# Three of four prompt tiles' experts: from gathered table rows to one dense pass over the table

## The chip, the cores and the metric

The kernel runs on one core of one Trainium2 chip. The metric is device time in microseconds (us) of one execution; lower is better. A core has TensorE (PE, matrix multiply; its weight loads are shown as PEld), VectorE (DVE), ScalarE (ACT), GpSimd (POOL) and SyncE (SP). POOL and SP issue the DMAs of this kernel.

## What is computed

One layer of a decoder over 512 prompt tokens (four tiles of 128) and 32 sample tokens: an input projection, two token mixers (an attention with compressed, selected and window branches, and an mLSTM), an output projection with layer norm, and then the PEER layer, the part that matters here, again with a residual and a layer norm:

```python
def one(xb):                                   # xb: 128 tokens x 1024
    q = (xb @ w_pq).reshape(PEER_BLOCK, PEER_HEADS, 2, PEER_QDIM // 2)
    s = jnp.einsum('phcd,hckd->phck', q, sub_keys).astype(jnp.float32)
    ts, ti = lax.top_k(s, PEER_TOPK)
    cand = ts[:, :, 0, :, None] + ts[:, :, 1, None, :]
    cidx = ti[:, :, 0, :, None] * N_KEYS + ti[:, :, 1, None, :]
    fs, fpos = lax.top_k(cand.reshape(PEER_BLOCK, PEER_HEADS, -1), PEER_TOPK)
    eidx = jnp.take_along_axis(cidx.reshape(PEER_BLOCK, PEER_HEADS, -1), fpos, axis=-1)
    g = jax.nn.softmax(fs, axis=-1)
    u = u_tab[eidx]
    v = v_tab[eidx]
    a = jax.nn.gelu(jnp.einsum('pd,phkd->phk', xb, u).astype(jnp.float32), approximate=False)
    return jnp.einsum('phk,phkd->pd', (g * a).astype(v.dtype), v)
```

There are 128 x 128 = 16384 experts. Expert number i * 128 + j has one row of 1024 numbers in `u_tab` and one in `v_tab`; the kernel holds them side by side in one table `uv` of 8 KB rows (134 MB). A token uses 8 heads x 16 = 128 of them ("slots"). All arithmetic is float32.

## The kernel before

All buffers are slices of one SBUF tensor, `arena`; the eight PSUM banks are `PB[0..7]`. Each engine's program is written out by hand, in the order in which it runs, with semaphores between engines; there is no scheduler. The phases, with times of the profile:

* 0 to 773 us: input projection, mLSTM, the prompt's attention, output projection and first layer norm. Not touched by the change.
* From 773 us, `query(t)` for the four prompt tiles t = 0..3: PE transposes the tile (8 transposes), makes the PEER queries (128 products of 128 columns) and the 16 sets of sub-key scores. `retrieve(t)` on DVE finds the 16 best of each set, then the 16 best sums of each head, then (L1469 to L1473) the indices, and last the gate weights `gw`, for which it needs an exponential of ACT (`gate_exp`). It hands on `eidx_u[:, t, :]`, the 128 expert numbers of each token. It raises `s_idx`. Tiles 0 to 2 are retrieved one after the other; the retrieval of tile 3 is the first of the "pieces" below.
* From 949 us to the end, the gathered experts, in iterations of 8 slots: POOL (L677) issues for each slot one indirect DMA that brings 128 table rows, one per token (1 MB), into one of 8 ring buffers `uv[r]`. DVE (`dot_rows`, L1635) multiplies the u half of each with the tokens and sums to one dot product per token. ACT applies Gelu (L1304), DVE multiplies with the gates (L1645). Of each four slots, two are summed by DVE into `acc_v` (`weigh_rows`, L1652); for the other two ACT makes a diagonal matrix of the weights (L1309) and PE multiplies it with the v half (two products of 512 columns each, L696), summing in PB[0] and PB[1]. A ring buffer is free for the next gather once PE or DVE has used it. There are 64 iterations for the four prompt tiles and 4 for the sample (whose 32 tokens x 128 slots are folded to 128 rows x 32 slots): 544 gathers.
* The "pieces": all work of the sample's attention is cut into pieces on PE, ACT and DVE, and after iteration j each engine does `pieces_at(j)` of them, by a table `AFTER` made from weights: the compression of 16 chunks of each cached K and V (8 steps, each with 32 transposes and 32 products of 508 columns), two rounds G of attention over the cache, then output projection, layer norm, queries and retrieval of the sample, whose own 4 iterations come last. Their chunks of 1 MB come by indirect DMAs of POOL (`load_chunk`, L654) in a ring of two; the weights come from SP.
* When a tile's 16 iterations are done, a layer norm (`layer_norm`, L1408 to L1420) and the store of its output.

Of the kernel before, what the change touches and what calls it, by code (L numbers as in the profile page):

```python
# [22 lines left out]
P = 128  # L23
D = 1024
# [24 lines left out]
QB = P // NS  # L49
INW = 3360  # L50
# [7 lines left out]
def const_layout():  # L58

    at, out = 0, {}  # L60
    for name, n in (("ident", 128), ("ident4", 32), ("grp", 128), ("winm", 4), ("newm", 64), ("iota", 16), ("pm8", 1),
                    ("seltok", 256), ("seltokT", 64), ("hind", 8), ("ones", 1), ("forced", NSEL), ("eps", 1),

                    ("cos", TILES * 32), ("sin", TILES * 32), ("tri", 128), ("sblk", 128), ("hb", 32),
                    ("selh", 512), ("caus", 128), ("cvalid", PT * PBLK), ("cadd", PT * PBLK)):
        out[name] = (at, n)
        at += n
    return out, at
# [5 lines left out]
def const_array():  # L74
# [46 lines left out]
    put("pm8", (p % 8)[:, None])  # L121
    put("hind", (n * NG + g)[:, None] == np.arange(NH)[None, :])
# [12 lines left out]
def program(nc, i, o):  # L135

    ctx = ExitStack()
    with ctx:
# [214 lines left out]
        ring_at = mid + 10986  # L353
# [18 lines left out]
        p6 = Place(ring_at - 8 * 128 - 24)  # L372
# [3 lines left out]
        diag = [p6.take(128) for _ in range(NR)]  # L376
        uv = [p6.take(2 * D) for _ in range(NR)]

# [12 lines left out]
        pm = Place(mid, ring_at - 8 * 128 - 24)  # L391
# [20 lines left out]
        pv_s = Place(mid + 8192, ring_at - 8 * 128 - 24)  # L412
# [5 lines left out]
        s_pg = sem("pages_loaded")  # L418
# [63 lines left out]
        s_free = sem("ring_quarters_multiplied")  # L482
        s_vf = sem("ring_rows_added")
        s_uv = [sem(f"expert_rows_loaded{k}") for k in range(NR)]
# [3 lines left out]
        s_dg = sem("diagonals_done")  # L488
        s_y = sem("experts_summed")
        s_fin = sem("y_done")  # L490

# [17 lines left out]
        K0, PER_STEP, PER_G = 7, 6, 11  # L509
# [7 lines left out]

        GATHERS = [SLOTS] * PT + [SLOTS // QB]
        IT0 = [sum(GATHERS[:t]) // NR for t in range(TILES)]
        N_IT = IT0[PT]  # L520


        AFTER = [int((sum(WEIGHT[:k]) + WEIGHT[k] / 2) * (N_IT - 2) / sum(WEIGHT)) for k in range(N_PIECES)]
        assert IT0[PT - 1] <= AFTER[K_NORM] < N_IT - 1
# [16 lines left out]
        def norm_of(t):  # L541

            return PT + t + (1 if t >= PT - 1 else 0)

        def slots_of(j):

            t = max(t for t in range(TILES) if IT0[t] <= j)
            return t, NR * (j - IT0[t])


# [12 lines left out]
        def rest_sync(sp):  # L563
# [40 lines left out]
            sp.wait_ge(s_idx, PT)  # L604
# [21 lines left out]
            for t in range(TILES):  # L626
                sp.wait_ge(s_fin, t + 1)
# [5 lines left out]
        def rest_gpsimd(pool):  # L633
            pool.dma_start(pages, i["pages"]).then_inc(s_pg, 16)
# [11 lines left out]
            def load_chunk(n):  # L646
                what, v, b = GA[n]
                if n < NC_P + 2:
                    pool.wait_ge(s_idx, PT)
# [15 lines left out]
            for n, used in uses.items():  # L665
                j = AFTER[uses.get(n - 2, K0 - 2)] + 1
                assert j <= AFTER[used]
                issue.setdefault(j, []).append(n)

            def iteration(j):  # L670
                t, s0 = slots_of(j)
                for r in range(NR):
                    if j and r % 4 == 0:
                        pool.wait_ge(s_free, 2 * (j - 1) + r // 4 + 1)
                    if j and r % 4 == 2:
                        pool.wait_ge(s_vf, 2 * (j - 1) + r // 4 + 1)
                    nc.gpsimd.indirect_dma_start(uv[r], None, i["uv"],  # L677
                                                 bass.IndirectOffsetOnAxis(eidx_u[:, t, s0 + r:s0 + r + 1], 0))\
                        .then_inc(s_uv[r], 16)

            pool.wait_ge(s_qf, 4 * PT)
            for j in range(N_IT):
                if j in IT0:
                    pool.wait_ge(s_idx, IT0.index(j) + 1)
                iteration(j)
                for n in issue.get(j, ()):
                    load_chunk(n)
            pool.wait_ge(s_idx, TILES)
            for j in range(N_IT, N_IT + GATHERS[PT] // NR):
                iteration(j)  # L690

        def rest_tensor(pe_eng):
# [376 lines left out]
            def iteration(j):  # L1069
                t, s0 = slots_of(j)  # L1070
                M = ROWS[t]
                n = 0
                for r in (0, 1, 4, 5):
                    n += 1
                    pe_eng.wait_ge(s_dg, 4 * j + n)
                    for c2 in range(2):
                        last = mm(PB[c2][0:M, :], diag[r][:, 0:M], uv[r][:, D + c2 * 512:D + c2 * 512 + 512],
                                  s0 + r == 0, False)
                    if r % 4 == 1:
                        last.then_inc(s_free, 1)  # L1080
                if s0 == GATHERS[t] - NR:
                    pe_eng.wait_ge(s_vf, 2 * (j + 1))
                    for c2 in range(2):
                        last = mm(PB[c2][0:M, :], (ident if t < PT else C("ident4"))[:, 0:M],
                                  acc_v[:, c2 * 512:c2 * 512 + 512], False, True)
                    last.then_inc(s_y, 1)

            pe_eng.wait_ge(s_qe, 4 * PT)
            todo = pieces()
            for j in range(N_IT):  # L1090
                if j in IT0[1:]:
                    pe_eng.wait_ge(s_lv, PT + IT0.index(j))
                iteration(j)
                for _ in range(pieces_at(j)):
                    next(todo)
# [1169 lines left out]
```

## Time and profile before

| | us |
|---|---|
| time, median of 2 runs (2858.52 to 2867.22) | 2862.87 |
| span of the profiled execution, first to last instruction | 2849.4 |
| PE busy | 1959.6 (69%) |
| DVE busy | 1637.4 (57%) |
| POOL busy | 652.7 (23%) |
| ACT busy | 397.6 (14%) |
| moved by DMA | 680.20 MB, mean 239 GB/s |

Busy times are sums over the span; a busy PE is not PE at its peak. One product of the program (one `matmul` of float32) shows as two matmul records in the trace, each with its weight load, and so does one transpose: a row with x32 has 16 products. PEclk is the clock granted to TensorE as a share of 2.4 GHz; 0.5 is 1.2 GHz. In timelines a run of like instructions is one row: start, length, count, and in brackets how long the engine was idle before and who released it.

### The profile page before, as it was taken

To read this page: it belongs to the slowest core of one execution; us is meant where nothing else is said; L and a number is where in the kernel's file an instruction comes from. 1 tells how busy PE (TensorE), PEld (TensorE's weight loads), DVE (VectorE), ACT (ScalarE), POOL (GpSimd) and SP (SyncE) were. 2 spreads that over 40 slices of the span, in tenths; PEclk is the share of its full clock that TensorE was granted. 3 is DMA by queue.
4 is the path that set the end of the run, shared out by engine and by line. 5 is a ranking of instruction groups with operands and counts; after the bars stand their busy time and mean duration, and the time that the engine had idled before them with its cause. 6 is when DMAs were issued, how large, how long until landed. Compare 5 with 4: busy or idle time off the path is not lost.

```text
span 2849.4 us, 19084 instructions
## 1 busy us (share of the span) xinstructions
PE 1959.6 (69%) x6466; PEld 1073.8 (38%) x6466; DVE 1637.4 (57%) x3431; ACT 397.6 (14%) x993; POOL 652.7 (23%) x585
## 2 busy tenths in 40 slices
PE   7997789997786522677777776775666676852334
PEld 4433556695486411333233333332233232631110
DVE  3303733302369887565666666655765666477766
ACT  1101123211011100111111011101121111010010
POOL 0000000000000213343344343332433342232232
PEclk9998755556997766789889888997888887676677
DMA  3214160003000457899989999896988889885586
GB/s 109 89 74 34 5 212 1 1 1 158 34 1 1 173 207 321 363 382 363 372 345 357 378 373 360 329 372 261 365 345 317 339 330 403 351 354 236 236 332 266
DMA packets 114049, 680.20 MB, mean 239 GB/s; under 512 B 28768, under 2 KB 32544, under 8 KB 36448
## 3 DMA queue, kind: packets, MB, share of 16 engines
q0 software_dynamic: 83168, 604.55, 53.6%
q1 hardware_dynamic: 30784, 74.44, 8.1%
q8 instruction: 51, 0.84, 0.1%
q14 instruction: 46, 0.38, 0.0%
HBM read 672.55 MB, written 10.55 MB: 240 GB/s over the span
## 4 chain that ended last, share of the span: by engine, by line
PE 35%; DMA 21%; DVE 19%; POOL 7%; issue 5%; ACT 2%; POOLq 0%; DVEq 0%; ACTq 0%
PE bank L696 31%; DMA arena<-in_uv,arena 21%; POOL arena L677 7%; DVE arena L1635 4%; PE bank L708 3%; DVE arena L1430 3%; DVE arena L1427 2%; PE bank L1733 2%; DVE arena L1432 1%; ACT arena L1309 1%; DVE arena L1652 1%; DVE arena L1472 1%; DVE arena L1473 1%; DVE arena L1469 1%; ACT arena L1107 1%
## 5 line engine op out<-in xcount | busy, mean ns | idle before, releaser
L696 PE MATMUL bank<-arena 128*128 128x512 f32 (+13 forms) x4672 | 1513.1, 487 | 783.6 <-ACT arena L1309 658.4
L696 PEld LDWEIGHTS bank<-arena 128*128 128x128 f32 (+4 forms) x4672 | 809.4, 224 | 1423.3 <-ACT arena L1309 703.3
L677 POOL DMA_INDIRECT arena<-in_uv,arena x544 | 616.7, 1134 | 1671.2 <-PE bank L696 1537.7
L1635 DVE CUSTOM_DVE_ANT_0 arena<-arena 128x1024 f32<-128x1024 f32 x544 | 655.4, 1225 | 440.2 <-DMA arena<-in_uv,arena 436.5
L1652 DVE SCALAR_TENSOR_TENSOR arena<-arena 128x1024 f32<-128x1024 f32 x267 | 343.2, 1285 | 9.5
L1733 PE MATMUL bank<-arena 128*128 128x512 f32 (+13 forms) x972 | 312.0, 481 | 46.1 <-DVE arena L2086 15.3
L1733 PEld LDWEIGHTS bank<-arena 128*128 128x128 f32 (+3 forms) x972 | 157.9, 197 | 199.6 <-issue 160.9
L708 PE MATMUL bank<-arena 128*128 128x128 f32 (+3 forms) x716 | 141.5, 342 | 36.1 <-DVE arena L1395 11.8
L1304 ACT ACTIVATE arena<-arena 128x4 f32<-128x4 f32 x136 | 27.7, 204 | 881.6 <-DVE arena L1635 877.6
L1107 ACT ACTIVATE arena<-bank 128x512 f32<-128x512 f32 (+6 forms) x229 | 112.3, 517 | 231.4 <-PE bank L708 209.0
L708 PEld LDWEIGHTS bank<-arena 128*128 128x128 f32 (+3 forms) x716 | 97.2, 172 | 122.2 <-issue 73.5
L1309 ACT ACTIVATE arena<-arena 128x128 f32<-128x128 f32 (+1 forms) x272 | 93.1, 389 | 172.4 <-DVE arena L1645 171.9
L1348 DVE TENSOR_TENSOR bank<-bank,arena 128x128 f32<-128x128 f32 x64 | 19.2, 300 | 124.4 <-PE bank L696 124.3
L643 POOL DMA_DIRECT2D arena<-out_p_kc x2 | 1.4, 686 | 375.3 <-DMA out_p_vc<-arena 375.3
L1645 DVE TENSOR_TENSOR arena<-arena 128x4 f32<-128x4 f32 x136 | 22.1, 162 | 105.4 <-ACT arena L1304 104.0
L1427 DVE MAX8 arena<-arena 128x8 f32<-128x128 f32 (+3 forms) x240 | 59.0, 321 | 38.9 <-ACT arena L1206 38.4
L1430 DVE FIND_INDEX8 arena<-arena 128x8 uint32<-128x128 f32 (+3 forms) x240 | 76.2, 328 | 0.0
L2046 DVE TENSOR_TENSOR arena<-arena 128x256 f32<-128x256 f32 (+3 forms) x10 | 3.9, 390 | 110.6 <-ACT arena L1876 110.3
L1408 DVE SCALAR_TENSOR_TENSOR arena<-arena,bank 128x512 f32<-128x512 f32 (+1 forms) x20 | 12.8, 682 | 78.2 <-PE bank L696 78.2
L1134 ACT ACTIVATE arena<-bank,arena 128x128 f32<-128x128 f32 (+3 forms) x64 | 33.8, 528 | 132.9 <-DVE arena L1350 132.9
L1162 ACT ACTIVATE arena<-bank,arena 128x508 f32<-128x508 f32 (+1 forms) x20 | 12.2, 610 | 240.4 <-PE bank L696 240.4
L1635 DVE DVE_READ_ACCUMULATOR2_ANT arena<- 128x1 f32 x544 | 44.6, 82 | 0.0
(219 smaller groups left out, 683.4 us busy)
## 6 DMA issues: line engine op xcount, KB each, us to landing
arena<-in_w_pq SPq DMA_DIRECT2D x8, 2048.0 KB, 12.8
arena<-in_w_in SPq DMA_DIRECT2D x6, 2048.0 KB, 7.6
arena<-in_uv,arena POOLq DMA_INDIRECT x544, 11.0
arena<-in_w SPq DMA_DIRECT2D x4, 2048.0 KB, 13.8
arena<-in_w_out SPq DMA_DIRECT2D x4, 2048.0 KB
arena<-in_xT SPq DMA_DIRECT2D x1, 2176.0 KB, 8.5
arena<-in_C SPq DMA_DIRECT2D x1, 2064.0 KB, 10.3
out_s_C<-arena SPq DMA_DIRECT2D x1, 2064.0 KB
```

Of the source, the lines that this page charges most:

```text
L677: nc.gpsimd.indirect_dma_start(uv[r], None, i["uv"], bass.IndirectOffsetOnAxis(eidx_u[:, t, s0 + r:s0 + r + 1], 0))\
L696: return te.matmul(out, l, r, start=start, stop=stop)
L708: return te.transpose(out, in_, ident[0:parts, 0:parts])
L1107: sc.activation(dst, src_of(PB[6 + n % 2]), ACT.Copy).then_inc(s_te, 1)
L1134: sc.activation(PX[:, u % 2, 0:L], PB[u % 2][:, 0:L], ACT.Exp, bias=nbu[:, u % 4:u % 4 + 1], scale=SCALE, accum_out=rsu[:, (u // NH) % 2, ...
L1309: sc.activation(diag[r][:, 0:M], idm, ACT.Copy, scale=w8[:, r:r + 1]).then_inc(s_dg, 1)
L1427: last = ve.max(vals[0:R, g, 8 * k:8 * k + 8], from_[g])
L1430: last = ve.max_index(idx[0:R, g, 8 * k:8 * k + 8], vals[0:R, g, 8 * k:8 * k + 8], from_[g])
L1432: last = ve.match_replace(spare[g], vals[0:R, g, 0:8], src[g], NEG * 10)
L1635: last = ve.tensor_tensor_reduce(out=uv[r][:, 0:D], in0=uv[r][:, 0:D], in1=x_sb[:, t, :], scale=1.0, scalar=0.0, op0=ALU.mult, op1=ALU.add ...
L1652: last = ve.scalar_tensor_tensor(acc_v, uv[r][:, D:2 * D], w8[:, r:r + 1], acc_v, ALU.mult, ALU.add)
L1733: return te.matmul(out, l, r, start=start, stop=stop)
```

## The change

Tile 0 and the sample keep their gathers. Tiles 1, 2 and 3 (`DENSE`) are computed for every expert of the table:

1. **The gate matrix.** `retrieve` runs in the order 1, 2, 3, 0, all ahead of the pieces, and for the dense tiles it keeps i and j of each slot apart. `one_hots(n)` then builds, 8 tokens at a time, the one-hot rows of i (`ohi`) and of j times the gate weight (`ohj`): three DVE operations on 128 x 1024 for 8 tokens, 16 times a tile. PE multiplies them, one product of 128 columns for each token (384 in all), which gives the token's 128 x 128 matrix of gates over (i, j). ACT copies it, four tokens at a time, to a 64 KB per partition buffer `stage`, and SP writes each tile's 8.4 MB to DRAM (`g_rows`, in pieces of 128 tokens, 512 bytes).
2. **Gathers.** Slots come in 32 groups of 4 for tile 0 and 8 groups of 4 for the sample, in a ring of two groups. PE takes no part in them now; DVE sums all slots. Group 0 waits for `s_idx` of tile 0, which comes after the three dense tiles, and for the three writes of `g_rows`. The first 24 groups run beside the pieces (`pieces_at(g)`); the 16 that are left run inside the dense pass, one per 7 chunks.
3. **The dense pass**, after the last piece: 128 chunks j of 128 experts. SP loads u (0.5 MB), v (0.5 MB) and the gates (0.2 MB) of the chunk. PE transposes u (8 transposes), ACT copies it in two halves, PE multiplies it with the 384 tokens (8 products of 384 columns), ACT applies Gelu, DVE multiplies by the gates, and two chunks later PE multiplies with v and sums in PB[0..5] (6 products of 512 columns). Layer norms and stores of tiles 1 to 3 and of the sample come at the very end.

```diff
-            for t in range(PT - 1):
+            def one_hots(n):
+                dve.wait_ge(s_se, 4 * PT)
+                dve.wait_ge(s_ije, n + 1)
...
+                for b in range(P // OB):
...
+                    ve.tensor_tensor(ohi[z], io, slot_i, ALU.is_equal)
+                    link(ve.tensor_tensor(ohj[z], io, slot_j, ALU.is_equal))
+                    ve.tensor_tensor(ohj[z], ohj[z], slot_w, ALU.mult).then_inc(s_oh, 1)
+                    settle(s_oh)
+            for n, t in enumerate(DENSE):
                 for _ in retrieve(t):
                     pass
+                one_hots(n)
+            for _ in retrieve(0):
+                pass
...
+            for n in range(ND):
+                sp.wait_ge(s_gev, P // 4 * (n + 1))
+                sp.dma_start(g_rows[:, :, n * P:(n + 1) * P].rearrange("j i t -> i j t"), stage).then_inc(s_gw, 16)
...
+            for j in range(NK):
+                if j >= NU_:
+                    sp.wait_ge(s_up, 2 * (j - NU_ + 1))
+                sp.dma_start(u_ring[j % NU_], i["uv"][P * j:P * j + P, 0:D]).then_inc(s_ul[j % NU_], 16)
+                if j >= NV_:
+                    sp.wait_ge(s_yj, j - NV_ + 1)
+                sp.dma_start(g_ring[j % NV_], g_rows[j]).then_inc(s_vg[j % NV_], 16)
+                sp.dma_start(v_ring[j % NV_], i["uv"][P * j:P * j + P, D:2 * D]).then_inc(s_vg[j % NV_], 16)
...
-            pool.wait_ge(s_qf, 4 * PT)
-            for j in range(N_IT):
-                if j in IT0:
-                    pool.wait_ge(s_idx, IT0.index(j) + 1)
-                iteration(j)
+            pool.wait_ge(s_idx, 1)
+            pool.wait_ge(s_gw, 16 * ND)
+            for g in range(N_G0):
+                group(g)
...
+            def dots(j):
+                pe_eng.wait_ge(s_ue, 2 * (j + 1))
+                for c in range(KC):
+                    last = mm(PB[6 + j % 2][:, 0:TD], uT[j % 2][:, c, :], hTd[:, c, :], c == 0, c == KC - 1)
+                    if c == KC - 1:
+                        last.then_inc(s_ap, 1)
+                    if 3 <= c < 7:
+                        u_transpose(j + 1, c - 3)
+
+            def sums(j):
+                pe_eng.wait_ge(s_vg[j % NV_], 32 * (j // NV_ + 1))
+                pe_eng.wait_ge(s_pm, j + 1)
+                for n in range(ND):
                     for c2 in range(2):
+                        last = mm(PB[2 * n + c2][:, :], P_ring[j % NP_][:, n * P:(n + 1) * P],
+                                  v_ring[j % NV_][:, c2 * 512:(c2 + 1) * 512], j == 0, j == NK - 1)
+                    if n == 0:
+                        for c in range(4, KC):
+                            u_transpose(j + 3, c)
+                last.then_inc(s_yj, 1)
```

On PE, behind the last prompt query, this stood before (L696 is a product, L708 and L872 are transposes; 128x512 are the gathered experts, 128x508 the compression):

```order
L872 MATMUL bank<-arena 128x128 x8
L696 MATMUL bank<-arena 128x128 x144
L696 MATMUL bank<-arena 128x512 x48
L708 MATMUL bank<-arena 128x128 x32
L696 MATMUL bank<-arena 128x512 x8
L696 MATMUL bank<-arena 128x508 x16
```

and this stands there now (L745 is a product, L757 and L921 are transposes):

```order
L921 MATMUL bank<-arena 128x128 x8
L745 MATMUL bank<-arena 128x128 x144
L757 MATMUL bank<-arena 128x128 x3
L745 MATMUL bank<-arena 128x128 x128
L757 MATMUL bank<-arena 128x128 x3
L745 MATMUL bank<-arena 128x128 x128
L757 MATMUL bank<-arena 128x128 x3
L745 MATMUL bank<-arena 128x128 x128
L757 MATMUL bank<-arena 128x128 x32
L745 MATMUL bank<-arena 128x508 x32
```

The gate products came in ahead of the pieces, and the gathers' products are gone from between the pieces.

The dense pass itself has nothing before it to compare with; this is one chunk on PE (dots of j with half the transposes of j + 1, then the sums of j - 2 around the other half):

```order
L745 MATMUL bank<-arena 128x384 x4
L757 MATMUL bank<-arena 128x128
L745 MATMUL bank<-arena 128x384
L757 MATMUL bank<-arena 128x128
L745 MATMUL bank<-arena 128x384
L757 MATMUL bank<-arena 128x128
L745 MATMUL bank<-arena 128x384
L757 MATMUL bank<-arena 128x128
L745 MATMUL bank<-arena 128x384
L745 MATMUL bank<-arena 128x512 x2
L757 MATMUL bank<-arena 128x128 x4
L745 MATMUL bank<-arena 128x512 x4
```

It stands 126 times like this, and at the two ends without the part that has no chunk yet or no more.

On DVE, the end of the first dense tile's retrieval (L1606 is the gate weights, L1618 the hand-over) and the start of its one-hots:

```order
L1604 TENSOR_REDUCE arena<-arena 128x8
L1605 RECIPROCAL arena<-arena 128x8
L1606 TENSOR_TENSOR arena<-arena 128x128
L1618 COPY arena<-arena 128x8
L1647 TENSOR_TENSOR arena<-arena 128x1024
L1648 TENSOR_TENSOR arena<-arena 128x1024
L1649 TENSOR_TENSOR arena<-arena 128x1024
L1647 TENSOR_TENSOR arena<-arena 128x1024
```

Before, the next tile's search (`MAX`) followed L1487, the counterpart of L1606, at once; now 48 operations of 128x1024 stand between, three times over.

## Rows read from the trace of the kernel before

**Rows 1.** The page, 40 slices of 71 us: busy tenths, PE clock, DMA.
```profile
PE   7997789997786522677777776775666676852334
...
DVE  3303733302369887565666666655765666477766
...
PEclk9998755556997766789889888997888887676677
DMA  3214160003000457899989999896988889885586
```
**Rows 2.** Busy by stretch: us, PE, PEld, DVE, ACT, POOL, clock, DMA share, GB/s.
```profile
972.00:2849.00 1877.00, 1142.45 (x3022) 516.60 (x3022) 1224.34 (x2097) 237.18 (x600) 639.26 (x568) 0.80 0.84 331
```
**Rows 3.** Groups of that stretch on PE: records, then busy us and mean ns.
```profile
L696 PE MATMUL bank<-arena 128*128 128x512 f32 x1040 | 631.3, 764 | 605.7 <-ACT arena L1309 605.6
L696 PE MATMUL bank<-arena 128*128 128x508 f32 x512 | 225.3, 592 | 3.4 <-ACT arena L1107 3.4
L696 PE MATMUL bank<-arena 128*32 128x512 f32 x184 | 113.9, 763 | 90.5 <-ACT arena L1309 52.7 <-DVE arena L1578 17.6 <-ACT arena L1107 11.3
```
**Rows 4.** Waits, whole span: engine and line, released by: total us, times, longest.
```profile
POOL arena L677 <- PE bank L696: 1537.7, 117, 569.3
...
PE bank L696 <- ACT arena L1309: 658.4, 126, 31.1
...
DVE arena L1635 <- DMA arena<-in_uv,arena: 436.5, 299, 9.1
```
**Rows 5.** Timeline of POOL: the first gather.
```profile
949.24 1.02 POOL L677 DMA_INDIRECT arena<-in_uv,arena  x1 [569.25 <-PE bank L696]
```
**Rows 6.** Timeline of DVE: first and last instruction of the retrieval of tile 0.
```profile
809.52 3.20 DVE L1427 MAX8 arena<-arena 128x8 f32<-128x128 f32 x16 [38.40 <-ACT arena L1206]
...
863.41 0.29 DVE L1487 TENSOR_TENSOR arena<-arena 128x128 f32<-128x128 f32 x1
```
**Rows 7.** Timeline of PE: output projection, then the prompt queries.
```profile
697.54 13.93 PE L696 MATMUL bank<-arena 128*128 128x512 f32 x32
...
773.84 34.92 PE L696 MATMUL bank<-arena 128*128 128x128 f32 x288 [0.69 <-ACT arena L1107]
808.60 1.04 PE L872 MATMUL bank<-arena 128*128 128x128 f32 x8
810.43 32.42 PE L696 MATMUL bank<-arena 128*128 128x128 f32 x288 [0.80 <-ACT arena L1107]
...
863.78 34.35 PE L696 MATMUL bank<-arena 128*128 128x128 f32 x288 [20.05 <-ACT arena L1107]
```
**Rows 8.** Timeline of PE and ACT in a compression step: transposes, copies.
```profile
1266.11 1.03 PE L708 MATMUL bank<-arena 128*128 128x128 f32 x8
1266.80 1.08 ACT L1107 ACTIVATE arena<-bank 128x512 f32<-128x512 f32 x2 [8.57 <-PE bank L708]
1267.45 1.14 PE L708 MATMUL bank<-arena 128*128 128x128 f32 x8 [0.31 <-issue]
```
**Rows 9.** Clock by stretch, columns as in rows 2.
```profile
50.00:100.00 50.00, 50.00 (x198) 23.57 (x198) 21.88 (x46) 7.69 (x18) 0.00 (x0) 1.00 0.11 43
200.00:250.00 50.00, 50.00 (x137) 23.42 (x136) 0.00 (x0) 4.50 (x10) 0.00 (x0) 1.00 0.18 68
500.00:577.00 77.00, 77.00 (x236) 50.75 (x236) 26.67 (x74) 23.06 (x66) 0.00 (x0) 0.50 0.00 1
773.00:822.00 49.00, 47.51 (x400) 47.12 (x400) 12.40 (x84) 6.96 (x12) 0.00 (x0) 0.94 0.00 1
1190.00:1500.00 310.00, 230.63 (x552) 102.14 (x551) 195.31 (x287) 42.38 (x109) 118.54 (x106) 0.90 0.91 361
```
**Rows 10.** Groups by form, whole span: count, busy us, mean ns.
```profile
L1635 DVE CUSTOM_DVE_ANT_0 arena<-arena 128x1024 f32<-128x1024 f32 x544 | 655.4, 1225 | 440.2 <-DMA arena<-in_uv,arena 436.5
...
L1652 DVE SCALAR_TENSOR_TENSOR arena<-arena 128x1024 f32<-128x1024 f32 x267 | 343.2, 1285 | 9.5
...
L1107 ACT ACTIVATE arena<-bank 128x512 f32<-128x512 f32 x150 | 83.8, 594 | 172.4 <-PE bank L708 159.8 <-PE bank L872 12.6
...
L1419 DVE TENSOR_TENSOR arena<-arena 128x1024 f32<-128x1024 f32 x8 | 9.8, 1226 | 0.3
```
**Rows 11.** DMA issues, whole span: count, KB each, us to landing.
```profile
arena<-in_w_pq SPq DMA_DIRECT2D x8, 2048.0 KB, 12.8
...
arena<-in_uv,arena POOLq DMA_INDIRECT x544, 11.0
```
**Rows 12.** While 256 KB outputs leave in 512-byte rows, columns as in rows 2.
```profile
380.00:395.00 15.00, 13.10 (x46) 9.57 (x44) 5.80 (x23) 5.96 (x24) 0.00 (x0) 0.50 0.95 305
```
**Rows 13.** Timeline of DVE and SP: the last layer norm and the last store.
```profile
2840.22 1.27 DVE L1408 SCALAR_TENSOR_TENSOR arena<-arena,bank 32x512 f32<-32x512 f32 x2 [5.73 <-PE bank L696]
...
2845.73 1.21 DVE L1420 TENSOR_TENSOR arena<-arena 32x1024 f32<-32x1024 f32 x1
2846.97 0.34 SPq L628 DMA_DIRECT2D out_y<-arena  x1
```

More of the change, by code:

```diff
@@ new lines, in rest_tensor @@
+            for c in range(KC):
+                u_transpose(0, c)
+            for j in range(NK):
+                dots(j)
+                if j >= 2:
+                    sums(j - 2)
+                else:
+                    for c in range(4, KC):
+                        u_transpose(j + 1, c)
+            sums(NK - 2)
+            sums(NK - 1)
+            pe_eng.wait_ge(s_vf, 2 * (N_G0 + N_GS))
+            pe_eng.wait_ge(s_pg, NK)
+            for c2 in range(2):
+                last = mm(PB[6 + c2][0:NS, :], C("ident4"), acc_v[:, c2 * 512:c2 * 512 + 512])
@@ L1311, in rest_scalar, with group_gelu @@
[L1311 to L1320 removed]
+            def group_gelu(g):
+                z = slice(GR * (g % 2), GR * (g % 2) + GR)
+                act.wait_ge(s_dot, g + 1)
+                sc.activation(gel[:, z], dots[:, z], ACT.Gelu).then_inc(s_gl, 1)
@@ new lines, in rest_scalar, with u_copy @@
+            todo = pieces()
+            for g in range(N_B):
+                group_gelu(g)
+                for _ in range(pieces_at(g)):
+                    next(todo)
+            for n in range(ND):
+                drain8(hTd[:, :, n * P:(n + 1) * P], P)
+            def u_copy(j, half):
+                if j < NK:
+                    act.wait_ge(s_up, 2 * j + half + 1)
+                    if j >= 2 and half == 0:
+                        act.wait_ge(s_ap, j - 1)
+                    sc.activation(uT[j % 2][:, 4 * half:4 * half + 4, :],
+                                  PB[6 + j % 2][:, :].rearrange("p (c j) -> p c j", c=4), ACT.Copy).then_inc(s_ue, 1)
@@ new lines, in rest_scalar @@
+            for half in range(2):
+                u_copy(0, half)
+            for j in range(NK):
+                u_copy(j + 1, 0)
+                act.wait_ge(s_ap, j + 1)
+                if j >= NP_:
+                    act.wait_ge(s_yj, j - NP_ + 1)
+                sc.activation(P_ring[j % NP_], PB[6 + j % 2][:, 0:TD], ACT.Gelu).then_inc(s_pg, 1)
+                u_copy(j + 1, 1)
+                g, k = group_at(j)
+                if g is not None and k == 2:
+                    group_gelu(g)
+                if g == N_G0 - 1 and k == 5:
+                    std(N_LAST0, P)
@@ new lines, in weigh_rows @@
+            def weigh_rows(g, rows):
+                t, s0 = group_of(g)
+                z = slice(GR * (g % 2), GR * (g % 2) + GR)
+                if 0 in rows:
+                    dve.wait_ge(s_gl, g + 1)
+                    link(ve.tensor_tensor(w8[:, z], gel[:, z], gw[:, t, s0:s0 + GR], ALU.mult))
+                for r in rows:
+                    k = GR * (g % 2) + r
+                    if s0 + r == 0:
+                        last = ve.tensor_scalar(acc_v, uv[k][:, D:2 * D], w8[:, k:k + 1], None, ALU.mult)
```

346 lines of the change are left out of this document (196 added, 150 removed).

## Prediction

> **What bounds the kernel now.** I read first the busy slices of the page, then the busy time of the stretch behind the prompt's retrieval, then the waits. From 972 us on the DMA engines are 80 to 99% busy in most slices [rows 1]; over the 1877 us to the end they move 331 GB/s at a share of 0.84, while PE is busy 1142 us and DVE 1224 us [rows 2]. This stretch is the gathers: 544 of 1 MB. But the waits say that it is not bandwidth alone. POOL's gathers wait for PE to free a ring buffer (1538 us, of which 569 are the one wait before the first gather), PE waits for ACT's diagonals (658 us), DVE for gathered rows (437 us) [rows 4]: a loop through all engines with a ring of eight. An iteration of 8 MB takes about 1877 / 68 = 27.6 us. Before 972 us the change moves nothing but the last 160 us.
>
> The expectation that speaks for the change is plain: 384 of 544 gathers go, 403 MB, and one pass of 134 MB plus 25 MB of gates written and read back replaces them. If DMA were all that counted, this would be worth hundreds of us. What decides is what PE is given in exchange.
>
> **The price of a product.** 32 records, 16 products of 512 columns, take 13.93 us [rows 7], 0.870 us each, with the clock at full. The prompt's queries, 144 products and transposes of 128 columns, take 34.92 us [rows 7], 0.243 each. Between the two a column costs 1.633 ns, so 384 columns cost 0.661 us (worked out; no row shows this form for this kind of product). Four transposes take 1.03 us [rows 8], 0.258 each.
>
> **The dense pass.** A chunk is 8 products of 384 columns (5.29 us), 6 of 512 (5.22) and 8 transposes (2.06): 12.57 us. 128 chunks: 1609 us. Nothing else in a chunk is near that. DMA brings 1.2 MB and its share of a gather group, 4 MB / 7: 1.8 MB, 5.4 us at 331 GB/s [rows 2]. ACT has two copies of 0.594 [rows 10] and a Gelu of about 0.5, DVE a product of 384 columns (0.5) and 4/7 of a gathered slot of 1.225 + 0.08 + 1.285 us [rows 10], 2.0 us. The PE order leaves ACT time to copy: the first half is transposed inside the dots, the second half between the sums, and 4 products of 512 (3.5 us) follow before the next dots need it; the gates' product is wanted two chunks later. So PE waits for nothing and sets the pace.
>
> One rule of the Trainium skill speaks for a cheaper transpose: "TensorE: Matmul & The Clock Gate", Terms, says that trn2 has a transpose mode that is four times as fast for float32. By it a transpose would be an estimated 0.065 us and the pass some 198 us shorter, 1411 us. The row of four transposes in 1.03 us does not show that mode, and the new transposes are made by the same call; I leave it out.
>
> **What goes.** The gathers' products on PE: 1040 records and 68 of the 184 with 32 columns of weights, 631.3 + 42 us [rows 3]. PE's work left in the pieces is 1142 - 631 - 42 = 469 us. Gone too: the diagonals on ACT.
>
> **From the queries to the first gather.** DVE began with tile 0 at 809.5 and took 54.2 us [rows 6]. Now it begins with tile 1, whose scores are done at 843 [rows 7]. The queries no longer stop for the gates' exponential (the 20 us idle before the third, [rows 7]), so they end at about 916; that exponential now stands behind all four on ACT, so the first retrieval ends at about 919 instead of 898. Each one-hot block of a dense tile is 48 DVE operations of 128x1024 at 1.226 us [rows 10], 58.8 us, plus about 2 for the hand-over through PE and ACT: 61. PE's 128 products a tile (31 us) and ACT's 32 copies (19 us) lie under it. Then 919 + 61 = 980; two more tiles at 54 + 61 give 1210; tile 0's retrieval 1264. The write of a tile's 8.4 MB has the next 54 us of retrieval for cover: at 305 GB/s, as outputs in 512-byte rows left [rows 12], it takes 28 us. With no such cover, at half the rate, the last write would still end about then. The first gather goes out at 1266 instead of 949 [rows 5]: 317 us later, of which the retrieval of tile 3 (54) was only moved.
>
> **The pieces beside 24 groups.** No row shows them without the gathers' work. Below: PE's 469 us. Above: that plus all of DVE's work on 96 slots in series, 249 us, the sample's retrieval of 54 and some 100 us for loads that nothing hides: 870. By stages: a compression step is 8 fills at 1.4 us (the fills' distance, [rows 8]), 32 products of 508 columns at 0.88 [rows 3], about 3 for the output: 42 us, eight of them 336, and 20 at the start for 4 MB of weights and the first chunks behind the first gathers (12.8 and 11.0 us to landing, [rows 11]). A round of attention is 25 fills (36), some 20 products of 512 (17), 88 of 128 (21), about 15 of reductions and exponentials, about 40 waiting for chunks (eight, 11 us each, two buffers), about 15 behind DVE's gathered slots: 145, twice 290. The tail: weights 13, projection 14, layer norm 7, weights 13, 128 narrow products 36, scores 5, retrieval 54, and DVE's slots between its pieces 15: 157. Sum 803; I take 800, nearer the upper bound, since the tail is one long chain.
>
> **The end.** Filling the pass (24 transposes, first load, first chunk) 12 us; behind it four layer norms of 6.8 us and the store [rows 13], 30 us; before, one of these stood there.
>
> **Sum.** 1266 + 800 + 12 + 1609 + 30 = 3717 us of span. The span of before is 2849.4 with a median of 2862.87, so 13.5 lie around it: 3730 us, 30% slower. PE's busy time alone, 1960 - 673 + 1609 + 93 for the gate products = 2989 us, is more than the whole span now.
>
> **Rivals.**
> *The pass at a lower clock.* The clock was 1.00 in every stretch of long back-to-back products (50 to 100, 200 to 250 us) and 0.94 for 128-column ones, but 0.50 from 500 to 577 us though PE was busy throughout with short ones [rows 9]. A chunk is five sixths long products, so I expect 1.00. At 0.90, as from 1190 to 1500 us with PE idle a quarter of the time [rows 9], the pass takes 1788 us and the whole 3910. At 0.50 it would be 3218 us and 5340 in all. The same size of loss comes if ACT or the semaphores leave 1.4 us idle a chunk.
> *The pieces cost little more than PE's share.* If DVE's slots and the chunk loads hide, they take 550 to 650 us: 3480 to 3580.
> *Not slower: PE has room.* The pass goes as fast as its loads, 5.4 us a chunk or 691 us, which gives 2810 us, 2% faster. Such a pace needs products at less than half their price: it turns to slower above (2849 - 1266 - 800 - 42) / 128 = 5.8 us a chunk. For it speaks only that the weight loads fill 23.57 of 50 us where PE is busy for all 50 [rows 9]; against it, that 16 products in a row, with no gap between them, took 0.870 us each [rows 7]. The Trainium skill, "Perfetto Trace Analysis", Identifying the Most-Contended Engine, says that LDWEIGHTS busy share and not matmul busy time tells how near TensorE is to its limit; by that the 47% would mean room, and the 13.93 us for 16 products say that there is none for float32.
>
> **Chances.** My forecast, pass at full clock and pieces of 700 to 900 us (3630 to 3830): 0.62. Short pieces, 3480 to 3630: 0.14. Longer pieces, gaps or a clock near 0.9, 3830 to 4000: 0.18. Half clock: 0.04. Not slower: 0.02, of which half faster by over 2% (about what a measurement can tell from no change). I predict 3730 us; 3510 to 3930 holds the forecast and most of its two neighbours.
>
> **What would show it.** In the profile after: first gather at 1266 us, DVE without a gap from 843 to there but for the wait at about 898, one-hot operations of 1.23 us; the pass beginning at about 2080; 12.6 us from chunk to chunk, PE busy 99% there with clock 1.00, DMA share under 0.4. A chunk below 12 us would refute the product's price, above 13.5 the claim that nothing but PE counts. A first gather after 1300 would mean that the writes of the gates are not hidden. The weakest term is the 800 us of the pieces.

## The result

The changed kernel takes 3520.68 us (median of 2 runs, 3518.03 to 3523.32) against 2862.87: 1.2306 times as long, 95% interval 1.2246 to 1.2367. Slower, as forecast, and inside the range, but not where the forecast itself lay: 3730 was 209 us too high, and 3521 is below the band of 3630 to 3830 that had the chance of 0.62. It lies in the band of the short pieces, 3480 to 3630 (0.14), and the pieces were not what was short. Which term was, the account behind the experiments says.

One statement ahead of the prediction has to be put right first, since most of that miss hangs on it. It says that a transpose shows as two matmul records like a product. It does not: a transpose is one record. The rows were there to see: the eight transposes of a query tile are the row L872 x8 in 1.04 us [rows 7], and the row L708 x8 in 1.03 us is eight transposes, not four [rows 8].

### The profile page after: what moved, and what is told of

The parts are those of the page before. It is cut to its first block, busy times and chain, and to the rows that moved or that the text cites. A ratio compares the mean times of both kernels' runs of the same rounds, so it can differ in the third digit from the quotient of the medians.

```text
span 3521.5 us, 27624 instructions
## 1 busy us (share of the span) xinstructions
PE 2869.3 (81%) x10771; PEld 1703.2 (48%) x10771; DVE 1254.3 (36%) x2724; ACT 589.7 (17%) x1106; POOL 202.8 (6%) x201
## 2 busy tenths in 40 slices
DMA packets 163281, 462.71 MB, mean 131 GB/s; under 512 B 28816, under 2 KB 98128, under 8 KB 134800
## 4 chain that ended last, share of the span: by engine, by line
PE 67%; DVE 16%; DMA 4%; ACT 2%; issue 2%; POOL 1%; DVEq 0%; SPq 0%; ACTq 0%
PE bank L745 59%; PE bank L757 6%; DMA arena<-in_uv,arena 3%; DVE arena L1548 2%; DVE arena L1649 2%; DVE arena L1647 2%; DVE arena L1648 1%; PE bank L1884 1%; DVE arena L1545 1%; ACT arena L1203 1%; DVE arena L1782 1%; DVE arena L1550 1%; DVE arena L1800 1%; POOL arena L727 1%; DVE arena L1587 1%
## 5 line engine op out<-in xcount | busy, mean ns | idle before, releaser
L745 PE MATMUL bank<-arena 128*128 128x384 f32 (+13 forms) x7920 | 2365.6, 452 | 175.4 <-DVE arena L1649 80.0
L745 PEld LDWEIGHTS bank<-arena 128*128 128x128 f32 (+5 forms) x7920 | 1294.5, 206 | 957.3 <-issue 616.2
L757 PE MATMUL bank<-arena 128*128 128x128 f32 (+2 forms) x1749 | 361.8, 303 | 314.8 <-DVE arena L1618 107.1
L757 PEld LDWEIGHTS bank<-arena 128*128 128x128 f32 (+2 forms) x1749 | 235.0, 155 | 535.5 <-issue 212.7
L1884 PE MATMUL bank<-arena 128*128 128x512 f32 (+13 forms) x972 | 318.2, 488 | 44.3 <-DMA arena<-in_w_in 14.4
L1419 ACT ACTIVATE arena<-bank 128x512 f32<-128x512 f32 x256 | 153.0, 598 | 1193.3 <-PE bank L757 1193.3
L727 POOL DMA_INDIRECT arena<-in_uv,arena x160 | 162.4, 1015 | 2120.0 <-DVE arena L1800 1204.3
L1782 DVE CUSTOM_DVE_ANT_0 arena<-arena 128x1024 f32<-128x1024 f32 x160 | 189.0, 1222 | 217.6 <-DMA arena<-in_uv,arena 216.2
L1800 DVE SCALAR_TENSOR_TENSOR arena<-arena 128x1024 f32<-128x1024 f32 x158 | 203.1, 1285 | 5.6
L1328 ACT ACTIVATE arena<-bank 128x512 f32<-128x512 f32 x96 | 94.4, 1064 | 91.5 <-PE bank L745 91.5
L921 PE MATMUL bank<-arena 128*128 128x128 f32 (+1 forms) x104 | 18.4, 344 | 84.0 <-DVE arena L1615 67.3
L1647 DVE TENSOR_TENSOR arena<-arena 128x1024 f32<-128x1024 f32 x48 | 58.9, 1226 | 6.7 <-ACT arena L1322 4.7
L1649 DVE TENSOR_TENSOR arena<-arena 128x1024 f32<-128x1024 f32 x48 | 58.8, 1226 | 1.6
L921 PEld LDWEIGHTS bank<-arena 128*128 128x128 f32 (+1 forms) x104 | 15.3, 188 | 90.1 <-DVE arena L1615 67.6
## 6 DMA issues: line engine op xcount, KB each, us to landing
g_rows<-arena SPq DMA_DIRECT2D x3, 8192.0 KB, 30.4
```

The source lines that it names most:

```text
L727: nc.gpsimd.indirect_dma_start(uv[k], None, i["uv"], bass.IndirectOffsetOnAxis(eidx_u[:, t, s0 + r:s0 + r + 1], 0))\
L745: return te.matmul(out, l, r, start=start, stop=stop)
L757: return te.transpose(out, in_, ident[0:parts, 0:parts])
L1328: sc.activation(stage[:, :, 4 * b:4 * b + 4].rearrange("p j t -> p t j"), PB[bank % 2][:, :].rearrange("p (t j) -> p t j", t=4), ACT.Copy) ...
L1419: sc.activation(uT[j % 2][:, 4 * half:4 * half + 4, :], PB[6 + j % 2][:, :].rearrange("p (c j) -> p c j", c=4), ACT.Copy).then_inc(s_ue, 1)
L1647: ve.tensor_tensor(ohi[z], io, slot_i, ALU.is_equal)
```

## Time and profile after

The page of the changed kernel, its 40 slices of 88 us (busy tenths, PE clock, DMA), as [rows 1]:

```profile
PE   8996899789622438776555479999999999999996
...
DVE  3207432123799954243453631111112111111103
...
PEclk9996555599967869898776589999999999999998
DMA  2214400120033265464628344555444444553331
```

and its chain that ended last:

```profile
PE 67%; DVE 16%; DMA 4%; ACT 2%; issue 2%; POOL 1%; DVEq 0%; SPq 0%; ACTq 0%
```

The right half is one engine: PE at nine tenths and full clock, DVE at one tenth, DMA at 0.4 where the kernel before had 0.9. DMA moves 462.71 MB instead of 680.20; POOL is busy 203 us instead of 653, DVE 1254 instead of 1637. PE is busy 2869 us instead of 1960: more than the whole time before.

"PE busy" is a sum of records whose ends are modelled, so it says that PE was at work, not how near it is to its limit; the experiments have to show that.

The same by stretch (us, then PE, PEld, DVE, ACT, POOL, clock, DMA share, GB/s): from the first dense tile's retrieval to the first gather, three parts of the pieces, the dense pass.

```profile
846.00:1262.00 416.00, 174.88 (x1386) 163.91 (x1384) 382.88 (x981) 112.85 (x128) 0.00 (x0) 0.79 0.22 61
1262.00:1600.00 338.00, 256.35 (x796) 130.31 (x797) 132.88 (x176) 46.95 (x92) 77.48 (x75) 0.89 0.59 232
1600.00:1860.00 260.00, 158.88 (x781) 86.80 (x779) 106.90 (x178) 48.40 (x84) 41.28 (x42) 0.80 0.46 175
1860.00:2045.00 185.00, 83.78 (x355) 67.90 (x356) 112.64 (x302) 11.73 (x25) 23.91 (x17) 0.57 0.51 201
2045.00:3495.00 1450.00, 1444.08 (x4621) 763.60 (x4620) 242.80 (x352) 224.70 (x409) 56.54 (x60) 1.00 0.45 154
```

Four points of the timeline cut the span into the terms of the sum: POOL's first gather, the transposes with which PE starts to fill the pass, PE's first dots, and DVE's first layer norm behind the pass.

```profile
1262.06 1.02 POOL L727 DMA_INDIRECT arena<-in_uv,arena  x1 [877.35 <-DVE arena L1606]
```
```profile
2041.30 5.58 PE L921 MATMUL bank<-arena 128*128 128x128 f32 x24 [67.35 <-DVE arena L1615]
...
2050.26 4.54 PE L745 MATMUL bank<-arena 128*128 128x384 f32 x8 [0.69 <-ACT arena L1419]
```
```profile
3491.82 1.28 DVE L1526 SCALAR_TENSOR_TENSOR arena<-arena,bank 128x512 f32<-128x512 f32 x2 [14.38 <-PE bank L745]
```

| term | forecast, us | measured, us |
|---|---|---|
| to the first gather (949 before, [rows 5]) | 1266 | 1262 |
| pieces beside 24 groups | 800 | 779 |
| filling the pass | 12 | 9 |
| 128 chunks | 1609 | 1442 |
| the end | 30 | 30 |
| span | 3717 | 3521.5 |
| around the span | 13.5 | 1.8 (3523.32 for the execution profiled) |

The pieces have three stages. PE starts the compression of the cached K and V with the first row below, the two rounds of attention with the second, and the tail (output projection to retrieval) with the third:

```profile
1287.11 6.17 PE L757 MATMUL bank<-arena 128*128 128x128 f32 x28 [77.41 <-issue]
...
1625.98 1.60 PE L745 MATMUL bank<-arena 128*32 128x127 f32 x26 [0.52 <-DVE arena L1493]
...
1873.43 1.06 PE L921 MATMUL bank<-arena 32*128 32x32 f32 x8 [0.84 <-DVE arena L1761]
```

One chunk in the timeline of PE (a product is two records; the time from row to row is what counts, the lengths overlap):

```profile
2301.26 6.19 PE L745 MATMUL bank<-arena 128*128 128x512 f32 x16
2307.29 0.27 PE L757 MATMUL bank<-arena 128*128 128x128 f32 x1
2307.40 0.81 PE L745 MATMUL bank<-arena 128*128 128x384 f32 x2
2308.05 0.27 PE L757 MATMUL bank<-arena 128*128 128x128 f32 x1
...
2309.67 2.53 PE L745 MATMUL bank<-arena 128*128 128x384 f32 x6
2312.04 0.60 PE L757 MATMUL bank<-arena 128*128 128x128 f32 x4
2312.47 6.19 PE L745 MATMUL bank<-arena 128*128 128x512 f32 x16
```

It repeats after 11.21 us. (A row is named by its first record: x16 are the last four sums, 8 records of 512 columns, and the next chunk's first four dots, 8 of 384; the same holds for the rows of the experiments below.) A product of 384 columns takes 2308.05 - 2307.40 = 0.65 us, as forecast 0.661; a transpose takes 2307.40 - 2307.29 = 0.11 us, where 0.258 was forecast.

## Experiments

Each is the changed kernel with one edit, but where the text says otherwise. They ask three things: what a chunk is made of, what the pieces are made of, and whether float32 on PE is the whole price. e6, e7 and e9 were timed four times beside the kernel before, and their ratios are to that; of the others one execution each was timed, and they are compared by its span. How far one execution can be trusted shows in the start of the pass, 2041.3 us in the changed kernel: in e1, e2, e5 and e6, which change nothing ahead of it, it comes at 2047.4, 2048.5, 2045.5 and 2044.8 us. So some 7 us of a difference can be chance.

**e1: the transposes of the pass twice.**

```diff
-                    last = tr(PB[6 + j % 2][:, ...], u_ring[j % NU_][:, ...])
+                    for _ in range(2):
+                        last = tr(PB[6 + j % 2][:, ...], u_ring[j % NU_][:, ...])
```

> The changed kernel with each of the 1024 transposes of u in the dense pass issued twice (the result stays what it is). The changed kernel has a chunk of 11.21 us, 12.57 was forecast; the difference can only lie in the transposes, which the trace after shows with one record each. Theory (a transpose costs its start-to-start distance of 0.11 us): eight more a chunk add 0.9 us, 113 us in all, span about 3635 us, chunk 12.1 us. Rival (a transpose costs the 0.258 us of my forecast and the chunk is shorter for another reason): 2.06 us a chunk, 264 us, span 3785 us. Second rival (PE does not set the pace of the pass): no change, 3520 us.

Span 3635.6 us, 114 more: 108 in the pass and its filling (2047.42 to 3605.91 us, 1558.5 instead of 1450.5), 6 ahead of it. A chunk from sums to sums:

```profile
2312.44 6.19 PE L745 MATMUL bank<-arena 128*128 128x512 f32 x16
...
2323.66 1.04 PE L757 MATMUL bank<-arena 128*128 128x128 f32 x8
2324.53 1.89 PE L745 MATMUL bank<-arena 128*128 128x512 f32 x4
```

12.09 us instead of 11.21, so 0.110 us for each of the eight more. The first theory holds; the price I forecast is refuted, and so is the claim that something other than PE sets the pace.

**e2: one tile fewer in the pass.**

```diff
-                    last = mm(PB[6 + j % 2][:, 0:TD], uT[j % 2][:, c, :], hTd[:, c, :], c == 0, c == KC - 1)
+                    last = mm(PB[6 + j % 2][:, 0:2 * P], uT[j % 2][:, c, :], hTd[:, c, 0:2 * P], c == 0, c == KC - 1)
...
-                for n in range(ND):
+                for n in range(2):
```

ACT's Gelu and DVE's product with the gates take 256 columns instead of 384, too.

> The changed kernel with tile 3 left out of the dense pass alone: products of 256 columns instead of 384, sums of two tiles instead of three, so the output of tile 3 is not worked out; its gates are still built, written and loaded. Theory (PE sets the pace): a chunk loses 8 x 128 columns at 1.633 ns (1.67 us) and two products of 0.870 us, 3.41 us or 437 us in all: span 3085 us, chunk 7.8 us. That is what one tile costs in the pass, beside the 441 us that 16 iterations of 27.6 us cost a gathered tile in the kernel before. Rival (loads or the other engines set the pace, or the weight loads do, which 256 columns do not shorten): the chunk stays above 10 us, span above 3350 us.

Span 3089.0 us, 432 less (437 expected). The pass and its filling are 440 us shorter (2048.49 to 3059.30 us, 1010.8 instead of 1450.5); it began 7 us later:

```profile
2304.43 3.61 PE L745 MATMUL bank<-arena 128*128 128x512 f32 x12
...
2311.77 0.60 PE L757 MATMUL bank<-arena 128*128 128x128 f32 x4
2312.21 3.61 PE L745 MATMUL bank<-arena 128*128 128x512 f32 x12
```

7.78 us a chunk, 3.43 less. This is the number that explains the change: a tile costs 128 x 3.43 = 439 us in the pass, PE alone and bare, and its gate matrix and index search come on top. In the kernel before a gathered tile cost 16 iterations of 27.6 us, 441 us, and the sample's pieces lay beside that. The pass adds what does not grow with the tiles, 1442 - 3 x 439 = 125 us, of which the transposes are 113. So the pass does not win anything even for its own tiles, and the pieces, hidden until now, stand bare.

**e3: no gathers beside the pieces.**

```diff
             for g in range(N_B):
-                dot_rows(g, range(GR))
                 for _ in range(pieces_at(g)):
                     next(todo)
-                weigh_rows(g, range(GR))
```

and the same on POOL and ACT. So all of DVE's work on 96 of tile 0's slots goes, too, and tile 0's output is not complete.

> The changed kernel without the 24 groups of gathers beside the pieces (96 of tile 0's 128 slots are left out, on POOL, DVE and ACT); the pieces and the pass stay. The pieces take 779 us in the changed kernel (1262 to 2041), PE busy for 499 of them. Theory (the pieces are held up by the gathers' steps in ACT's and DVE's programs, as in the stall of 19 us from 1442 us on, where the chain goes DMA, dot product, Gelu, copy): about 140 us go, pieces about 640 us, span about 3380 us, pass unchanged at 1452 us. Rival (PE's work and the chunk loads alone set the pieces' time, the gathers hide): pieces 760 us or more, span 3500 us or more.

Span 3381.2 us, 140 less. The pieces and the pass of e3 by stretch, columns as above:

```profile
1262.00:1901.00 639.00, 489.65 (x1914) 278.62 (x1914) 114.12 (x345) 92.18 (x166) 35.69 (x38) 0.84 0.27 99
1901.00:3353.00 1452.00, 1447.46 (x4636) 766.66 (x4636) 239.24 (x349) 226.47 (x411) 52.58 (x56) 1.00 0.45 151
```

The pieces take 639 instead of 779 us with the same work on PE (490 against 495 us); the pass is what it was. 96 gathers, with DVE's and ACT's work on them, cost the pieces 140 us: 12 at the start, 46 in the compression, 75 in the two rounds and 7 in the tail (e3's stages start on PE at 1274.79, 1567.71, 1739.95 us and end at 1901.08). One such place in the changed kernel, in order of time: POOL's load of a chunk stands ahead of the gathers and waits for PE's transposes; the gathers go out late; DVE waits for them, ACT's Gelu waits for DVE, and behind that Gelu stand the copies that PE needs.

```profile
1440.77 1.50 POOL L705 DMA_INDIRECT arena<-in_vcmp,arena  x1 [27.41 <-PE bank L757]
1442.57 1.01 POOL L727 DMA_INDIRECT arena<-in_uv,arena  x1 [0.30 <-issue]
...
1452.92 1.23 DVE L1782 CUSTOM_DVE_ANT_0 arena<-arena 128x1024 f32<-128x1024 f32 x1 [8.82 <-DMA arena<-in_uv,arena]
...
1460.15 0.20 ACT L1404 ACTIVATE arena<-arena 128x4 f32<-128x4 f32 x1 [19.02 <-DVE arena L1782]
...
1460.89 1.97 PE L757 MATMUL bank<-arena 128*128 128x128 f32 x8 [19.05 <-ACT arena L1203]
```

**e8: ACT's Gelu behind its pieces.** This asks whether ACT's place of waiting is what passes the lateness on.

```diff
             for g in range(N_B):
-                group_gelu(g)
                 for _ in range(pieces_at(g)):
                     next(todo)
+                group_gelu(g)
```

> The changed kernel (float32) with one exchange in ACT's program: beside the pieces, the Gelu of group g stands behind ACT's pieces of group g instead of ahead of them. The trace after shows, at 1441 us, PE idle for 19 us because ACT stands at that Gelu, DVE at the dot products, and the gathers were issued late, behind a chunk load that waited for PE. e3 showed that the gathers hold the pieces up by about 140 us in all. Theory (ACT's place of waiting is what passes the gathers' lateness on to PE): most of that comes back, 60 to 120 us, span 3400 to 3460 us. Rival (DVE's own place in the order, or the DMA traffic, passes it on just as well): less than 30 us, span above 3490 us.

Span 3476.5 us: 45 less, between the theory's 60 and the rival's 30. The pass now starts at 1999 us, the pieces take 738 instead of 779. ACT's place carried about a third of the 140 us, and neither expectation is met. The waits of the pieces in e8:

```profile
ACT arena L1203 <- PE bank L757: 171.1, 68, 27.4
...
DVE arena L1794 <- ACT arena L1404: 144.3, 18, 31.0
DVE arena L1782 <- DMA arena<-in_uv,arena: 124.1, 24, 17.9
```

DVE now waits for the Gelu (144 us; 22 in the changed kernel) and still for the rows (124). DVE does its pieces between those two, so it can pass the lateness on in its turn; how much of the other 95 us comes by DVE and how much by the loads was not tried.

**e5: bfloat16 dots.** hTd and uT are bfloat16, written so by ACT's copies; the sums stay float32.

```diff
-        hTd = pda.take(KC * TD).rearrange("p (c t) -> p c t", c=KC)
+        hTd = pda.take(KC * TD // 2).bitcast(BF16).rearrange("p (c t) -> p c t", c=KC)
...
-        uT = [pda.take(D).rearrange("p (c j) -> p c j", c=KC) for _ in range(2)]
+        uT = [pda.take(D // 2).bitcast(BF16).rearrange("p (c j) -> p c j", c=KC) for _ in range(2)]
```

> Half of e6: only the 8 products with u and the tokens are bfloat16, the 6 products with v stay float32. Theory (each product's own price on PE, nothing else in the pass): from the trace of e6 a bfloat16 product of 384 columns takes 0.16 us from start to start, against 0.65 in float32, so a chunk falls from 11.21 to 7.3 us and the pass from 1452 to about 950 us: span 3020 us. Rival (the pass gets short only when the loads can run freely or when the sums are short): chunk above 8.5 us, span above 3170 us.

Span 3036.9 us, 17 more than expected. From sums to sums 7.34 us (the products are on L746 here):

```profile
2604.86 4.26 PE L746 MATMUL bank<-arena 128*128 128x512 f32 x12
...
2612.20 4.26 PE L746 MATMUL bank<-arena 128*128 128x512 f32 x12
```

3.87 us less than 11.21, for 8 products that fell from 0.65 to 0.16 us each.

**e6: dots and sums in bfloat16.** As e5, and also:

```diff
-                ve.tensor_tensor(P_ring[j % NP_], P_ring[j % NP_], g_ring[j % NV_], ALU.mult).then_inc(s_pm, 1)
+                ve.tensor_tensor(P16[j % NP_], P_ring[j % NP_], g_ring[j % NV_], ALU.mult).then_inc(s_pm, 1)
...
+                act.wait_ge(s_vg[j % NV_], 32 * (j // NV_ + 1))
+                if j >= 3:
+                    act.wait_ge(s_yj, j - 2)
+                sc.activation(v16[j % 3], v_ring[j % NV_], ACT.Copy).then_inc(s_w8, 1)
```

The six products of a chunk's sums read P16 and v16, and PE waits for v16.

> The changed kernel with the products of the dense pass in bfloat16: ACT writes the transposed u and the tokens as bfloat16 when it copies them from PSUM, DVE writes the weights as bfloat16, and ACT makes a bfloat16 copy of v (one more operation of 1024 columns a chunk). Transposes, loads, gates and the gathered tile stay float32. Theory (float32 products on PE are the whole price of the pass): a product of 512 columns falls from 0.87 to about 0.22 us, of 384 to 0.17, a chunk's PE work to 8 x 0.17 + 6 x 0.22 + 8 x 0.11 = 3.6 us, and the loads set the pace with 1.8 MB a chunk at 331 to 360 GB/s, 5.0 to 5.4 us: pass about 690 us instead of 1452, span about 2760 us, 3 to 4% faster than before the change. Rival (semaphore round trips between PE, ACT and DVE set a floor of 7 us or more once the products are short): pass above 900 us, 2970 us or more, slower than before.

2689.97 us, 0.9382 of the kernel before (0.9357 to 0.9406): faster. The pass, in two stretches:

```profile
2045.00:2450.00 405.00, 327.69 (x1806) 197.12 (x1806) 167.95 (x240) 214.15 (x347) 52.14 (x48) 0.90 0.99 375
2450.00:2660.00 210.00, 182.62 (x1034) 109.59 (x1034) 75.40 (x112) 119.23 (x193) 13.17 (x12) 0.93 0.94 340
```

615 us instead of 1451. In the first stretch DMA is the bound, at a share of 0.99, and PE's transposes wait 87 us in all for rows of u. I expected 690: the pass moves 375 GB/s and not 331, and at its end, where no gathers are left, a chunk takes 3.8 us, with PE busy again (53.6 of the 55 us from 2600 on). A product of 512 columns takes 0.22 us in this pass: from 2203.14 to 2204.67 PE makes four of them and four of 384 columns, which take 0.16 each.

Only here do the loads that were saved show in the time. Two things stand beside the gain. bfloat16 rounds u, the tokens, v and the weights, which the kernel before does not. And the kernel before was not run with bfloat16 products, so how much of the 6% is the dense pass and how much bfloat16 is not shown.

**e7: the one-hots in bfloat16, too.**

```diff
-                    ve.tensor_tensor(ohi[z], io, slot_i, ALU.is_equal)
-                    link(ve.tensor_tensor(ohj[z], io, slot_j, ALU.is_equal))
-                    ve.tensor_tensor(ohj[z], ohj[z], slot_w, ALU.mult).then_inc(s_oh, 1)
+                    for tt in range(OB):
+                        si, sj, sw = (ijw[:, k, OB * b + tt:OB * b + tt + 1] for k in range(3))
+                        ve.tensor_scalar(ohi[z][:, tt, :], iok, si, None, ALU.is_equal)
+                        last = ve.tensor_scalar(ohj[z][:, tt, :], iok, sj, sw, ALU.is_equal, ALU.mult)
+                    last.then_inc(s_oh, 1)
```

The one-hot buffers and the row of numbers `iok` that they are compared with are bfloat16, and e6's edit is in it.

> e6 with the one-hots in bfloat16, made with two operations of 128 columns for each token (compare, and compare times weight, with the slot's value as the scalar operand) instead of three of 1024 columns for eight tokens. The gates are rounded to bfloat16 and the gate products on PE are bfloat16. Theory (DVE's 59 us a tile of one-hots lie bare between the retrievals): 256 operations at about 0.1 us take 26 us, ACT's 32 copies of 1.064 us (34 us) become the bound of a tile, so a tile needs 36 us instead of 61: first gather at about 1187 us instead of 1262, span about 2615 us. Rival (an operation of 128 columns costs 0.2 us or more whatever its type, as 16 MAX8 of 128 columns took 3.2 us): 51 us a tile, first gather at 1235 us or later, span 2660 us or more.

2667.68 us, 0.9321 (0.9286 to 0.9355). The first gather goes out at 1235.78 us: the rival was right. In the timeline of DVE the two operations of a token start 0.16 and 0.22 us apart from the next:

```profile
935.47 0.31 DVE L1656 TENSOR_SCALAR arena<-arena 128x128 bf16<-128x128 bf16 x1
935.70 0.25 DVE L1655 TENSOR_SCALAR arena<-arena 128x128 bf16<-128x128 bf16 x1
935.86 0.31 DVE L1656 TENSOR_SCALAR arena<-arena 128x128 bf16<-128x128 bf16 x1
```

0.39 us a token, and with the hand-over 3.2 us for eight, against 3.66 for the three long float32 operations. Splitting long operations into short ones gave back nearly all that fewer and smaller ones saved.

**e9: e7 and e8 together.**

> e7 and e8 together, as the best version I can make of what was found. Theory: the gains add, since they lie in different stretches: e7's span less e8's gain, about 2530 us if these are 2615 and 85. Rival (the time won beside the pieces is given back in the pass, which waits for DMA): the same as e7.

2614.70 us, 0.9135 (0.9102 to 0.9169): 8.7% less time than the kernel before, the best here. In its profile the span is 2613.5 us, 54 less than e7's, where e8's exchange alone gave 45. The gains add: the pass starts at 1977.8 us instead of 2019.3, 42 us earlier, as e8's did. The pass itself took 606 us instead of 619; why is not shown. The 2530 us expected came from 2615 and 85, and both were too good.

## Why the prediction was right, and where it was off

**What decides.** Right. PE is the bound of the pass (busy 1444 of 1450 us, clock 1.00), e1 and e2 moved its length by the PE work they added and took away (108 us for 1024 transposes of 0.110, 440 for 437 forecast), and e5 and e6 show that float32 products are that work. It was forecast 30% slower and came out 23% slower. Of the 672 us of span that were lost, 313 are the later first gather and 359 the stretch from there to the end, 2259 us instead of 1900.

**How the 209 us come together.** All five terms were forecast too high or right: the 128 chunks by 167 us, the pieces by 21, the first gather by 4, the filling by 3, the end by nothing; 13.5 more were added around the span. That 3521 lies where the rival of the short pieces had its time (3480 to 3580) is luck: that rival wanted pieces of 550 to 650 us, and they took 779.

**The price of products.** Right: 0.65 and 0.87 us. The prediction said that a chunk below 12 us would refute this price. A chunk took 11.21 us and the price stands: the test named the wrong term, since the transposes were short enough to explain it alone.

**The price of a transpose.** The step that failed: "Four transposes take 1.03 us, 0.258 each". It counted two records for each; the row is of eight, and from start to start one takes 0.110 us (e1). Eight a chunk make 0.88 us and not 2.06, 151 of the 167 us that the pass was forecast too long. The products of a chunk took 10.33 us and not 10.51, another 23, and some 7 us at the two ends of the pass go the other way. The rule of the Trainium skill that was left out ("TensorE: Matmul & The Clock Gate", Terms: a transpose mode four times as fast for float32) was left out on the strength of that misread row. By it the pass was 1411 us; it was 1442, but 1411 was a quarter of the misread 0.258 and proves nothing. What the runs show is that a transpose of 128 columns costs half of a float32 product of 128 columns (32.42 us for 144, 0.225 each, [rows 7]), not a quarter. Whether the transpose itself sets the 0.110 us or its weight load is open: beside the eight transposes from 1437.99 us their eight weight loads fill 0.92 us, one behind the other, at about the same distance.

**To the first gather.** Right in its steps, 4 us off: DVE began at 848.6 us and not 843, and a block of one-hots took 58.5 us (920.75 to 979.24) and not 61. DVE had no gap over 2 us but the one at the first gate; the copies of the gates took ACT 1.06 us each where I wrote 0.6, but lay under DVE's 59 us; the writes of the gates landed after 30.4 us in the median, hidden.

**The pieces.** 779 for 800, but that is luck: several errors met, as the stages show.

| stage | forecast, us | measured, us | without the 96 gathers (e3), us |
|---|---|---|---|
| start | 20 | 25 | 13 |
| compression | 336 | 339 | 293 |
| two rounds | 290 | 247 | 172 |
| tail | 157 | 168 | 161 |

Transposes were counted twice as dear: an undisturbed compression step takes 36.3 us (PE's products of 508 columns start at 1294.81 and 1331.13), not 42, and the 25 fills of a round were 18 us too dear. The gathers' cost to the pieces was put at 15 us in each round and 15 in the tail; it is 140 (e3), and two stalls of 19 us bring the compression back to what was forecast. And the 40 us a round put down for waiting for chunks are not there without the gathers: in e3 a round takes 86 us, and PE waits 3.9 us for chunks in both together. I had looked for DVE's work in the way, and not at whose program each late gather stops.

**Around the span.** The 13.5 us between the profiled span and the median of before were not a fixed part but one execution beside others: every execution whose span and time are both on record took 1.8 us more than its own span. A sum is better compared with spans.

**The rivals.** The clock did not fall: 1.00 in the pass. Not slower: PE had no room, though its weight loads filled only 764 of 1450 us. "Perfetto Trace Analysis", Identifying the Most-Contended Engine, in the Trainium skill, names the busy share of the weight loads, beside the share of peak FLOPs, as the measure of how near TensorE is to its limit. The trace does not agree: the 53% would be room, and there was none. Each weight load took 0.19 us (630.5 us for 3584), and a record of a product 0.33 or 0.43 us from start to start, so the loads stood idle in between while the products followed each other without a gap, and e1 and e2 show each bit of PE's work in the time. The rival's end, the pass at the pace of its loads, is where e6 arrived by another way, and there it is faster than before.

## What to carry to other kernels

Before trading DMA for matmuls, price one unit of work both ways on the engine that will be the bound: here a tile cost 441 us gathered, with other work hidden beside it, and 439 us dense with nothing beside it. In float32 a product of 512 columns costs 0.87 us and the trade loses; in bfloat16 it costs 0.22 (e6), and with it the kernel is faster than the float32 one before. And when groups of one job are woven into another, look at which in-order program waits first: moving one Gelu behind its neighbours was worth about 45 us. And a sum that comes out right is no proof of its terms: count what a row holds (its records against the program's calls) before dividing by it.

## What was not expected of the hardware

- A float32 transpose of 128 x 128 on PE is one record and takes 0.110 us from start to start, half of a float32 product of 128 columns (0.225).
- In the pass DMA reached 375 GB/s at a share of 0.99 (e6), against 331 at a share of 0.84 over the gathers before [rows 2]; per busy engine the gathers were no slower (331 / 0.84 = 394, 375 / 0.99 = 379).
- A copy by ACT from PSUM to float32 in SBUF that scatters its 512 elements a partition 512 bytes apart takes 1.06 us, against 0.594 for one that doesn't [rows 10].
- DVE operations of 128 columns in bfloat16 start 0.16 to 0.22 us apart: 1024 columns cut into eight cost 1.3 to 1.8 us, more than one float32 operation of 1024, 1.23 us.
